# Expert gate and up weights by four consecutive DRAM rows on a partition, all gate chunks ahead of the up chunks

**Trace summary.** How to read it: one execution, slowest core, us unless ns; L and a number is a source line. 1 busy time by engine, 2 the same in 40 slices (tenths; PEclk the granted TensorE clock), 3 DMA queues, 4 the chain that set the end, 5 groups by cost and what they waited for, 6 DMA issues and landing times.

```text
span 1649.7 us, 21113 instructions
## 1 busy us (share of the span) xinstructions
PE 1546.0 (94%) x7347; PEld 1244.3 (75%) x7362; DVE 869.3 (53%) x1016; ACT 798.0 (48%) x910; POOL 907.8 (55%) x416
## 2 busy tenths in 40 slices
PE   6898987999999889999989999999999999999998
PEld 4676766777777668887767688877888777878886
DVE  4573566777777743334566533345333566653333
ACT  4543435676767543434446444444434344444433
POOL 4446323898999745554533455555555352245553
PEclk9999998999999999999999999999999999999999
DMA  9531433899999935564532665555555463145550
GB/s 326 204 118 51 131 101 129 317 357 340 325 338 356 327 127 191 179 199 156 197 111 76 247 197 192 180 177 179 180 197 183 153 205 128 61 157 182 188 165 26
DMA packets 186084, 315.64 MB, mean 191 GB/s; under 512 B 14480, under 2 KB 105248, under 8 KB 185888
## 3 DMA queue, kind: packets, MB, share of 16 engines
q1 hardware_dynamic: 180064, 301.21, 54.0%
q10 hardware_dynamic: 5952, 13.52, 2.4%
HBM read 313.65 MB, written 1.05 MB: 191 GB/s over the span
## 4 chain that ended last, share of the span: by engine, by line
PE 82%; DVE 7%; ACT 5%; issue 3%; POOL 2%; DMA 1%; ACTq 0%; SPq 0%; DVEq 0%; POOLq 0%
PE psum L558 18%; PE psum L560 18%; PE psum L559 18%; PE psum L756 5%; PE psum L758 5%; PE psum L757 5%; ACT sb_w_hi L1410 2%; PE psum L873 2%; PE psum L875 2%; PE psum L874 2%; POOL sb_w_lo L2539 2%; ACT sb_fb L1429 1%; PE psum L1104 1%; PE psum L745 1%; PE psum L1026 1%
## 5 line engine op out<-in xcount | busy, mean ns | idle before, releaser
L2539 POOL TENSOR_TENSOR sb_w_lo<-sb_raw,sb_w_hi 128x768 fp32r<-128x768 f32 (+1 forms) x284 | 838.0, 2965 | 571.3 <-ACT sb_w_hi L1410 571.1
L1811 DVE TENSOR_TENSOR sb_w_lo<-sb_raw,sb_w_hi 128x1280 fp32r<-128x1280 f32 (+1 forms) x284 | 502.6, 1771 | 381.7 <-ACT sb_w_hi L1410 380.8
L1410 ACT ACTIVATE sb_w_hi<-sb_raw 128x2048 fp32r<-128x2048 f32 x284 | 542.6, 1914 | 285.0 <-PE psum L560 143.9
L558 PE MATMUL psum<-sb_w_hi,sb_x_hi 128*128 128x512 f32 x1344 | 538.7, 401 | 32.0 <-DVE sb_x_lo L1838 18.2
L560 PE MATMUL psum<-sb_w_hi,sb_x_lo 128*128 128x512 f32 x1344 | 527.1, 392 | 0.0
L559 PE MATMUL psum<-sb_w_lo,sb_x_hi 128*128 128x512 f32 x1344 | 526.9, 392 | 0.0
L558 PEld LDWEIGHTS psum<-sb_w_hi,sb_x_hi 128*128 128x128 f32 x1344 | 254.3, 189 | 98.5 <-DVE sb_x_lo L1838 23.7
L560 PEld LDWEIGHTS psum<-sb_w_hi,sb_x_lo 128*128 128x128 f32 x1344 | 254.3, 189 | 55.1
L559 PEld LDWEIGHTS psum<-sb_w_lo,sb_x_hi 128*128 128x128 f32 x1344 | 254.7, 189 | 49.7
L756 PE MATMUL psum<-sb_w_hi,sb_h_r 128*128 128x512 f32 x352 | 137.6, 391 | 0.4
L758 PE MATMUL psum<-sb_w_hi,sb_h_r 128*128 128x512 f32 x352 | 137.0, 389 | 0.0
(11 more groups left out here) (297 smaller groups left out, 1377.6 us busy)
## 6 DMA issues: line engine op xcount, KB each, us to landing
sb_raw<-ffn_wg SPq DMA_DIRECT2D x88, 512.0 KB, 4.0
sb_raw<-ffn_wu SPq DMA_DIRECT2D x88, 512.0 KB, 4.9
sb_raw<-ffn_wd SPq DMA_DIRECT2D x88, 512.0 KB, 4.2
sb_raw<-w_expert_gate SPq DMA_DIRECT2D x64, 512.0 KB, 3.9
sb_raw<-w_expert_up SPq DMA_DIRECT2D x64, 512.0 KB, 4.9
sb_raw<-w_expert_down SPq DMA_DIRECT2D x64, 512.0 KB, 4.3
sb_raw<-w_in SPq DMA_DIRECT2D x24, 512.0 KB, 11.5
sb_raw<-diff_w_in SPq DMA_DIRECT2D x24, 512.0 KB, 4.5
```

The source lines that it names most:

```text
L558: pe.matmul(bank, xh, wh, start=first, stop=False)
L1410: act.activation(w_hi[:, n % SPLIT, :], raw[:, n % RAW, :], ACT.Copy).then_inc(hi_done, 1)
L1811: dve.tensor_tensor(w_lo[:, n % SPLIT, 0:lo_cut(n)], raw[:, n % RAW, 0:lo_cut(n)], w_hi[:, n % SPLIT, 0:lo_cut(n)].bitcast(F32), ALU.subtr ...
L2539: pool.tensor_tensor(w_lo[:, n % SPLIT, lo_cut(n):CHUNK], raw[:, n % RAW, lo_cut(n):CHUNK], w_hi[:, n % SPLIT, lo_cut(n):CHUNK].bitcast(F3 ...
```

**Starting point.**

| what | value |
|---|---|
| median of 3 runs | 1653.4 us (1650.02 to 1653.54) |
| profiled execution, its own time | 1651.45 us |
| its span in the trace | 1649.7 us |
| PE busy | 1546.0 us (94%) |
| POOL busy | 907.8 us (55%) |
| DVE busy | 869.3 us (53%) |
| ACT busy | 798.0 us (48%) |
| DMA, mean over the span | 315.64 MB, 191 GB/s |

**Computes.**

```python
D_MODEL = 1024
N_EXPERTS = 16
D_EXPERT = 512
...
    def expert_block(args):
        xb, e = args
        u = jax.nn.silu(xb @ w_e_gate[e]) * (xb @ w_e_up[e])
        return u @ w_e_down[e]
...
    y = jax.ops.segment_sum(y_rows.astype(jnp.float32) * row_gate[:, None], row_tok, num_segments=N + 1)[:N]
```

**Patch.** A gate or up chunk held, on partition p, rows 128k+p of gate and of up for two values of k, 512 values of each row, so a packet was 2 KB. Now chunks 0 and 1 are gate and 2 and 3 are up; partition p holds the four consecutive rows 512c+4p to 512c+4p+3, and each of the two transfers of a chunk takes two of them, 4 KB in one piece. To match, the gather reads every fourth column of the activations as its stationary operand, the gate and up matmuls run 12 in a row into one PSUM bank, the second chunk of the first expert waits for all four quarters of the gather (before: for two), and ACT takes the second gather's quarters in pairs.

```diff
                 def gate_up_rows(e, c):
 
-                    return [(i, w[e].rearrange("e (k p) c -> p (e k) c", p=P)[:, 2 * c:2 * c + 2, :], 2)
-                            for i, w in enumerate((gate, up))]
+                    w = gate if c < 2 else up
+                    rows_ = w[e].rearrange("e (c p j) n -> p (e c) (j n)", p=P, j=4)[:, c % 2:c % 2 + 1, :]
+                    return [(slice(1024 * i, 1024 * i + 1024), rows_[:, :, 1024 * i:1024 * i + 1024], 1) for i in range(2)]
...
+                def feature_rows(k):
+
+                    return slice(512 * (k // 4) + k % 4, 512 * (k // 4) + 512, 4)
+
...
-                            f = slice((2 * q + k) * P, (2 * q + k) * P + P)
+                            f = feature_rows(2 * q + k)
...
-                    if e == 0:
-                        pe.wait_ge(gathered_lo, max(2, c + 1))
+                    if e == 0 and c < 2:
+                        pe.wait_ge(gathered_lo, 2 * c + 2)
...
-                    for k in range(2):
-                        for u in range(2):
-                            col = slice(1024 * k + 512 * u, 1024 * k + 512 * u + 512)
-                            last = products(psum[:, u, :], xh[:, 2 * c + k, :], xl[:, 2 * c + k, :], w_hi[:, n % SPLIT, col],
-                                            w_lo[:, n % SPLIT, col], c == 0 and k == 0, c == 3 and k == 1)
+                    for j in range(4):
+                        k, col = 4 * (c % 2) + j, slice(512 * j, 512 * j + 512)
+                        last = products(psum[:, c // 2, :], xh[:, k, :], xl[:, k, :], w_hi[:, n % SPLIT, col],
+                                        w_lo[:, n % SPLIT, col], k == 0, k == KD - 1)
...
-                        act.wait_ge(gathered, 2 * w + q + 1)
+                        act.wait_ge(gathered, 2 * w + (q + 1 if w == 0 else q // 2 * 2 + 2))
```

**Effect.** The kernel needs nearly the same time, 0.38% more.

The changed kernel takes 1659.36 us (median of 12 runs, 1652.1 to 1664.41), the kernel before 1653.1 us (12 runs, 1648.44 to 1654.47). The ratio is 1.0038, 95% interval 1.0023 to 1.0053: slower by 3.8 to 8.8 us, and by 6.3 us in the medians.

A forecast was written before the change was run, and what follows sets the result against it. The prediction took POOL's share of the split to set the pace; 0 from the transfers and +0 to +2 us from the gathers took 1653.4 us to about 1653. It forecast 1653.0 us, range 1643 to 1658 us.

The forecast's parts named there:

- nobody waits for the transfers: Expert stage: no engine waits for a landing, ACT's copy waits for PE, so larger packets take 0 off the chain.
- the transfers might land sooner: Expert chunk loads: halving the packets of 64 of 96 chunks may land transfers sooner, before readers that do not wait; 0 us.
- POOL sets the pace in the middle of the expert stage: Middle of the expert stage: POOL, busy 56.25 of 60 us with a 2.957 us median operation, sets the pace.
- The 2.78 us given as what PE needs for a chunk: Expert stage: a PE chunk of 12 matmuls needs about 2.78 us, from 60 us over 259 matmuls.
- the term of the gathers: Both gathers: the strided operand and paired waits together add +0 to +2 us.
- if the strided operand doubled the gather's matmuls: Both gathers: doubled matmuls would cost 4 + 4 = 8 us, of which none to 2 was expected.
- The paired waits: Second gather: taking quarters in pairs lets ACT begin about half a group, 1 us, later.
- The way held most likely to the other side: Expert chunks: fewer packets speed POOL toward PE's 2.78 us, 0.1 us on each of 96, ending at 1644 us; faster, chance 0.28.

**Why the prediction was wrong.**

The forecast was 1653.0 us and no change, with 1643 to 1658 us as its range; the kernel took 1659.4 us, 6.3 us slower than before.

The main cause is the stationary operand of the gather, read with a stride of 16 bytes. Its weight loads went from 190 to 326 ns, on matmuls of only 256 columns, and the two gathers, both on the chain of waits, took 5.1 us more in the profiles. That it is the short matmul that leaves the longer load uncovered is argued from these durations, not shown by a run of its own. With the stationary operand alone made contiguous again the changed kernel took 1652.9 us, ratio 0.9998 to the kernel before; with the stride alone (and the waits that it needs) put into the kernel before, that took 1657.8 us, ratio 1.0026, interval 1.0013 to 1.0038.

Point by point:

- That nobody waits for the transfers, so that larger packets take nothing off the chain, was right. POOL's operation kept its median of 2.96 us, ACT's copies kept waiting for PE, and the kernel with everything but the stride had a ratio of 0.9998 (0.9989 to 1.0007). That the transfers might land sooner was not seen: the median to landing went from 4.4 to 4.9 us, without effect.
- That POOL sets the pace in the middle of the expert stage was misread, with no effect on the sum. PE was busy 59.33 of 60 us there, and the chain of waits from 440 to 480 us holds PE's matmuls and no piece of POOL. The 2.78 us given as what PE needs for a chunk is elapsed time over all matmuls counted, those outside the chunks among them, so it could not show POOL behind PE.
- The step that failed is the term of the gathers, put at 0 to 2 us. The prediction said that if the strided operand doubled the gather's matmuls, two gathers would cost 4 + 4 = 8 us, "of which I expect none to 2". The mechanism was named and its size thrown away without a row for it. Measured, the second gather went from 4.0 to 7.24 us, nearly the doubling; the first by 1.84 us only (1.61 us between two profiles of the old loads, with and without the stride, that met it at the same clock), as part of it runs at the lower clock, where the stride costs little (below). The sum is 5.1 us. The remaining 1.2 us of the 6.3 are not traced to a step; the interval of the whole, 3.8 to 8.8 us, is wider than that. The forecast of 1653.0 us also lay below the prediction's own sum, which gave 1653.4 to 1655.4 us, and its range ended at 1658 us, below the 1661.4 us of the doubled gathers.
- The paired waits, put at 1 us, cost nothing: alone in the kernel before they gave 1653.6 us, ratio 0.9998.
- The way held most likely to the other side, that fewer packets would free POOL down to PE's pace, did not occur: its operation took 2.957 and 2.956 us. As PE set the pace already, a faster POOL had little to give. The 1644 us named for this way took 0.1 us off each of 96 chunks; the two figures it was drawn from, 2.957 and 2.78 us, differ by 0.18 us.

The Trainium skill, in SBUF — State Buffer, section "Door 1: The DMA port swizzle", says that SBUF, the memory from which the operands are read, is read in lines of 16 bytes and that at least two reads have to fall into a line for full bandwidth. The traces agree at the full clock: at 8 bytes, where two columns would share a line, a load takes 195 ns, and at 16 bytes, with one column to a line, 326 ns. The same paragraph puts the stride that is still free at 4 fp32 values; the runs differ, as 4 is just the stride that costs and 2 is free, and the measurement decides.

**What to carry to other kernels.**

When a layout moves a rearrangement from DRAM into an operand of TensorE, price the load of that operand by its stride in bytes: at the full clock 8 cost 5 ns and 16 cost 136 ns for each load of 128 columns, and behind matmuls of 256 columns the latter moved their spacing from 0.119 to 0.226 us. Whether a longer matmul covers it was not run; look at the spacing of the matmuls that follow. Before enlarging packets, look for an engine whose idle time ends on a landing; here there was none, and a DMA share of 0.96 stood beside a queue that waited for free buffers. A term that is named and cannot be read from a row belongs in the range in its full size.

**What was not expected of the hardware.**

Nearly all of the stride's cost falls at the higher of TensorE's two clocks. The loads of the first gather in the kernel before, 263.4 to 265.5 us, at a granted clock of 0.50 (1.2 GHz), contiguous:

```profile
L826 PEld LDWEIGHTS psum<-sb_arena_r 128*128 128x128 f32 x10 | 2.2, 326 | 1.8 <-DVE sb_arena_r L2421 1.8
```

and after, 266.3 to 269 us, also at 0.50, strided:

```profile
L831 PEld LDWEIGHTS psum<-sb_arena_r 128*128 128x128 f32 x12 | 2.9, 337 | 1.8 <-DVE sb_arena_r L2425 1.8
```

The kernel with the old loads was also run with ACT's paired waits alone and with these and the stride. In these two the first gather starts at the same moment, so they compare better. From 266.3 to 269 us, both at 0.50, contiguous and then strided:

```profile
L826 PEld LDWEIGHTS psum<-sb_arena_r 128*128 128x128 f32 x13 | 2.8, 327 | 1.8 <-DVE sb_arena_r L2421 1.8
```

```profile
L827 PEld LDWEIGHTS psum<-sb_arena_r 128*128 128x128 f32 x12 | 2.9, 328 | 1.8 <-DVE sb_arena_r L2422 1.8
```

327 and 328 ns, and 13 loads against 12 in the same 2.7 us: at the lower clock the stride costs the gather about a tenth of its pace, where at the full clock it nearly doubles its time (1.91 and 3.62 us for 16 matmuls). At the full clock the contiguous load falls to 190 ns and the strided one stays at 326. So the strided load does not gain from the clock; what holds it, no run shows.

The two kernels with the stride of 16 bytes also spread more from run to run, 1652.1 to 1664.4 us (the changed kernel) and 1652.3 to 1661.9 us (the old loads with the stride), against 1650.0 to 1656.3 us in 29 runs of before. Their time follows the mean granted clock (0.983 with 1652.1 us, 0.976 with 1664.4 us in the changed kernel). The clock does not stand in for the stride, though: at one and the same mean clock of 0.980 the 4 runs with the stride average 1656.3 us and the 19 without it 1652.8 us, and at 0.977 it is 1661.1 us (5 runs) and 1654.7 us (8 runs). Why the distance grows as the clock falls, and why the spread is wider with the stride, stays open. Part of it arises after the experts: the profiles of the old loads with and without the stride are 4.6 us apart at the last down product (577.7 and 573.1 us) and 7.0 us at the end, with a granted clock of 0.86 and 0.93 from 570 to 620 us.
